# TensorE's loops over prompt tiles and feed forward chunks written out in a two-layer RWKV and pooling step

## What was changed

Three hardware loops in TensorE's program become Python loops, so that their bodies stand in the program once for each pass and every semaphore is compared with a constant. VectorE, ScalarE, GpSimd and SyncE keep their hardware loops. The function that turns a tile and a job's name into a job number now takes a whole number other than the last tile too.

```diff
@@ spot(i, name)
             if i is None:
                 return jv(name), 0
-            if isinstance(i, int):
+            if isinstance(i, int) and i == TILES - 1:
                 return J_LAST + LAST_JOBS.index(name), 0
             return J_WKV + WKV_JOBS.index(name), i
@@ run_pe(pe)
             pe.wait_ge(gsig_made, 2)
-            with pe.Fori(0, TILES - 1) as i:
+            for i in range(TILES - 1):
                 pe_tile(pe, i)
             pe_tile(pe, TILES - 1, last=True)
...
             pe_norm(pe, 1, J_N1)
-            with pe.Fori(0, CHUNKS) as i:
+            for i in range(CHUNKS):
                 pe_ffn(pe, 0, i)
             pe_norm(pe, 2, J_N2)
...
             pe_norm(pe, 3, J_N3)
-            with pe.Fori(0, CHUNKS) as i:
+            for i in range(CHUNKS):
                 pe_ffn(pe, 1, i)
             pe_norm(pe, 4, J_N4)
```

## The program it belongs to

```python
for i in range(DEPTH):                       # DEPTH = 2
    h = rmsnorm(x, norm_mix[i])
    if i % 2 == 0:                           # RWKV-7: r, k, v products, decay, gate,
        out, ... = rwkv7_time_mix(h, ...)    # a scan over tokens per head, then @ w_o
    else:                                    # causal means over 2, 4, 8, 16 tokens,
        out, ... = pool_mix(h, ...)          # then one product for each group
    x = x + out
    h = rmsnorm(x, norm_ffn[i])
    x = x + jnp.square(jax.nn.relu(h @ ffn_w1[i])) @ ffn_w2[i]   # 1024 -> 4096 -> 1024
y = rmsnorm(x, norm_final)
```

## Baseline

| what | value |
|---|---|
| median of three runs | 1521.79 us |
| the profiled execution, its own time | 1522.32 us |
| its span | 1520.3 us |
| TensorE matmul busy | 1438.9 us (95%) |
| TensorE weight load busy | 1383.5 us (91%) |
| VectorE busy | 713.3 us (47%) |
| ScalarE busy | 513.8 us (34%) |
| mean granted TensorE clock | 0.953 |

### Its profile

The page is one execution under the profiler, slowest core; times in us unless marked ns, Lnnn a source line. Parts: engine busy times, 40 slices in busy tenths (PEclk is TensorE's granted clock), DMA queues, the critical chain, the costliest instruction groups (busy, mean ns, idle before and its releaser), DMA issues.

```text
span 1520.3 us, 33819 instructions
## 1 busy us (share of the span) xinstructions
PE 1438.9 (95%) x14990; PEld 1383.5 (91%) x14990; DVE 713.3 (47%) x859; ACT 513.8 (34%) x661; POOL 29.2 (2%) x28
## 2 busy tenths in 40 slices
PE   5899998898999889999999999999499999999998
PEld 4899998898989885899999999999389999999998
DVE  7746257585762423744334234343774233343332
ACT  5433236363543334333223132132153123131234
POOL 0000001010110000000000000000000000000000
PEclk7999999999999759799999999999799999999999
DMA  5123300000030014022222222221222322223211
GB/s 153 56 84 103 98 1 3 4 3 4 3 58 4 9 41 116 28 84 84 87 85 97 92 83 83 83 83 55 69 71 89 106 83 83 83 83 104 85 60 59
DMA packets 108887, 100.90 MB, mean 66 GB/s; under 512 B 21552, under 2 KB 106872, under 8 KB 108786
## 3 DMA queue, kind: packets, MB, share of 16 engines
q1 hardware_dynamic: 108786, 99.36, 21.1%
HBM read 94.18 MB, written 5.18 MB: 65 GB/s over the span
## 4 chain that ended last, share of the span: by engine, by line
PE 61%; DVE 3%; issue 1%; ACT 1%; DMA 0%; ACTq 0%; DVEq 0%
PE ps L547 54%; PE ps L575 1%; DVE pool_sum L2015 1%; PE ps L561 1%; PE ps L912 1%; PE ps L879 1%; PE ps L1021 1%; PE ps L1020 1%; PE ps L1016 1%; PE ps L1004 0%; DVE r_all L1965 0%; DVE r_all L1960 0%; DVE xs_lo L1972 0%; DMA pool_state_rows<-in_state_pool 0%; DVE pool_diff L2021 0%
## 5 line engine op out<-in xcount | busy, mean ns | idle before, releaser
L547 PE MATMUL ps<-xs_hi,w_hi 128*128 128x272 f32 (+1 forms) x2656 | 555.4, 290 | 16.6 <-DVE xs_lo L1904 8.6
L547 PE MATMUL ps<-xs_hi,w_lo 128*128 128x272 f32 (+1 forms) x2656 | 552.9, 290 | 0.0
L547 PE MATMUL ps<-xs_lo,w_hi 128*128 128x272 f32 (+1 forms) x2656 | 551.0, 289 | 0.0
L547 PEld LDWEIGHTS ps<-xs_hi,w_hi 128*128 128x128 f32 (+1 forms) x2656 | 420.0, 189 | 20.4 <-issue 11.1
L547 PEld LDWEIGHTS ps<-xs_lo,w_hi 128*128 128x128 f32 (+1 forms) x2656 | 419.5, 189 | 0.5
L547 PEld LDWEIGHTS ps<-xs_hi,w_lo 128*128 128x128 f32 (+1 forms) x2656 | 416.4, 189 | 0.5
L1471 DVE TENSOR_TENSOR w_lo<-w_raw,w_hi 128x2048 fp32r<-128x2048 f32 (+1 forms) x83 | 188.7, 2273 | 165.0 <-ACT w_hi L1122 164.4
L1122 ACT ACTIVATE w_hi<-w_raw 128x2048 fp32r<-128x2048 f32 (+1 forms) x83 | 157.0, 1891 | 291.4 <-PE ps L547 286.0
L1822 DVE TENSOR_TENSOR x_res<-x_res,ps 128x544 f32<-128x544 f32 x64 | 46.1, 720 | 207.4 <-PE ps L547 207.4
L1285 ACT ACTIVATE square_tmp<-relu_tmp 128x544 f32<-128x544 f32 x64 | 42.2, 659 | 268.1 <-DVE relu_tmp L1816 268.1
L1816 DVE SCALAR_TENSOR_TENSOR relu_tmp<-ps,rstd 128x544 f32<-128x544 f32 x64 | 46.3, 723 | 130.0 <-PE ps L547 130.0
(11 more groups left out here) (314 smaller groups left out, 1409.8 us busy)
## 6 DMA issues: line engine op xcount, KB each, us to landing
w_raw<-in_ffn_w SPq DMA_DIRECT2D x64, 1024.0 KB, 5.2
w_raw<-in_rwkv_w_rkv SPq DMA_DIRECT2D x12, 1024.0 KB, 5.2
w_raw<-in_rwkv_w_o SPq DMA_DIRECT2D x4, 1024.0 KB, 6.3
x_rows<-in_x_prompt SPq DMA_DIRECT2D x4, 512.0 KB, 5.8
smp_state_rows<-in_state_wkv SPq DMA_DIRECT2D x8, 256.0 KB, 5.9
out_wkv_sample<-smp_state_out SPq DMA_DIRECT2D x8, 256.0 KB
out_y_prompt<-y_rows SPq DMA_DIRECT2D x4, 512.0 KB
w_raw<-in_rwkv_g SPq DMA_DIRECT2D x2, 640.0 KB, 6.0
```

Of the source, the lines that this page charges most:

```text
L547: mm = nc.tensor.matmul(bank(j, h)[0:w, 0:TH], wt[:, kw, c0:c0 + w], xt[:, kx, h * TH:(h + 1) * TH], start=(begins and n == 0 and wt is wh ...
```

## Forecast, written ahead of the run

The prediction took TensorE to bound the kernel around the change. Tile 1's 5.1 us and tile 2's 4.5 summed to about 9.6 us, so 1521.8 - 9.6 = 1512.2 us, with a range of 1507.5 to 1516.5.

## Timing with the edit

Faster: a run takes 0.52% less time than it did.

The changed kernel takes 1513.87 us (median of five runs, 1512.57 to 1515.54) beside 1521.79 us for the kernel before (five runs, 1520.71 to 1524.49): 7.9 us less, a ratio of 0.9948 with a 95% interval of 0.9935 to 0.996. The profiled executions differ a little more, 1512.9 us against 1522.32, with spans of 1510.8 and 1520.3 us.

A forecast was written before the change was run, and what follows sets the result against it.

The forecast's parts named there:

- The holes at the boundaries: Starts of prompt tiles 1 and 2: TensorE's wait after RT is the jump back's price, about 3.1 us at each.
- The slow start after a hole: First 64 matmuls after each hole, clock granted at 0.50: up to 2.8 us more in tile 1, 1.5 in tile 2.
- The feed forward worth nothing: Both feed forward loops: TensorE is already busy throughout near 777 us, so writing them out gains nothing.
- the price of the loop: Jumps back into tiles 1 and 2: about 3.1 us each, read from waits where the trace names only issue.
- VectorE's own jump: VectorE's kept loop: its jump back, hidden under TensorE's, may come to light at about 2.5 us a tile, leaving 1517.
- Straight code running dry: Written-out feed forward: 3 us lost in each of six later chunks would give about 1530 us; chance of slower 0.04.

## Review

### Why the prediction was right, and where it said too much

The main cause of the outcome: the tile loop's body was too long to stay with TensorE, so each of its two jumps back stood still for about 3 us while instructions were fetched, and the clock fell to half after it. Writing out the tiles alone took 1514.03 us beside 1524.32, the whole of the gain.

- **The holes at the boundaries.** The prediction took the wait between the end of VectorE's RT step and the first matmul of a tile, 3.2 and 3.0 us, as what the jump back costs, and put in 3.1 and 3.0. It fell to 0.15 us at both boundaries, a gain of 3.0 and 2.9 us. This term was right.
- **The slow start after a hole.** It expected 2.8 us for tile 1 and 1.5 for tile 2, less 0.8 us in tile 1 that TensorE would then wait for ScalarE. The slow start itself was as expected: over the first 64 matmuls tile 1 gained 2.80 us and tile 2 1.49. But at the first product (line 600) 1.73 and 0.85 us were left. The waits for ScalarE took about 1.1 us in tile 1, and about 0.6 in tile 2, where the prediction had put them at nothing. A hold of about the same length, three GpSimd operations that TensorE waits for ahead of tiles 1 and 2 in the changed kernel, with no jump, brought the slow matmuls back at one boundary (5.36 us instead of 3.84, at 0.54 of the clock) and not at the other. So the idle stretch can bring this second price, and not at every boundary.
- **A gain that it did not have.** In the state update late in a tile, between lines 753 and 763, the written-out tiles are 0.4 us shorter in tile 0 and 0.65 and 0.64 us in tiles 1 and 2; the looped tile 1 had a hole of 0.25 us there with no releaser but issue. The runs do not say what causes it.
- **The sum.** It forecast 9.6 us, 1512.2 in all. The spans of the profiled executions differ by 9.5 us and the medians by 7.9, at 1513.87 us. The tiles gave 10.2 us, of which 0.2 in tile 0; the other stages took some tenths back, and the runs of one kernel scatter by 3 to 4 us. From its first matmul to the end of the next RT, tile 1 went from 67.98 to 65.54 us and tile 2 from 67.16 to 65.55, 2.4 and 1.6 us against a net 2.0 and 1.5 in the prediction. That these came so close is partly luck: the wait for ScalarE that it left out in tile 2 and the gain in the state update that it did not know nearly cancel.
- **The feed forward worth nothing.** Right: 384.85 us for a layer before and after. But the step that read the jump as "the price of the loop" was too general. A loop as such has no such price; the length of its body does. The looped second chunk fetched no instructions. With two chunks in a body the same loop fetched 6 packets in 90 us of its second pass and stood still for 1.85 and 1.54 us, which made the two layers 3.9 us longer in all; the kernel took 1518.53 us beside 1522.74 for the kernel before, about half of the gain. In the other direction, a looped tile cut to 616 matmuls a pass started 0.3 us after TensorE fell idle with the jump still in place, while one of 820 matmuls kept holes of 3.63 and 3.06 us. The rows for this lay in the trace before: the instruction queue is empty through the second chunk and busy through every tile.
- **VectorE's own jump.** The prediction allowed 2.5 us a tile for it, a figure that no run shows. It did not come to light: after the change VectorE ends the last tile's work at 298.59 + 1.28 = 299.87 us and begins the next at 299.96, and its loop is still a loop.
- **Straight code running dry.** The strongest way to a slower time did not happen. Six packets a chunk were fetched behind the matmuls, and no hole appeared.

### What to carry to other kernels

Before writing a loop out, look at the instruction queue in its second pass: with no packets there, the body stays and the jump is free, and with packets in every pass the jump can cost a hole. Then look at the boundary itself: a wait of a few microseconds put down to issue, behind a releaser that is long done, is the price, and a half clock after it is a second one. Writing out the one loop that pays is enough, here one of three.

### What the runs showed of the hardware

- TensorE jumped back without fetching in bodies of 768 matmuls with 768 weight loads and of 616 with 616; it fetched again in bodies of 820 with 820, 1460 with 1460 and 1536 with 1536. The waits and register instructions of a body come on top and were not counted, so where the limit lies between the first and the third is open. In the Trainium skill, the page "Runtime: NRT & Kernel Launch", section "Instruction fetch mechanics", gives TensorE room for 2048 instructions, or 128 KiB. The shortest body that was fetched again has 1640 counted ones. Two written-out tiles brought 23 packets for 5840 counted instructions, 254 a packet, so that body is an estimated 6.5 packets of 16 KB, or 106 KB: what a loop may use was less than that room here.
- From the packet that moves ahead of a hole to the next matmul it took 2.8 to 3.2 us, in the tiles (3.06 and 2.98) and with two feed forward chunks in a body (3.21 and 2.83). How much of it shows as a hole depended on the matmuls still running: none in the tiles, 1.3 to 1.4 us in the feed forward.
- A looped pass fetches more than a straight one: from 305 to 405 us the looped tiles brought 19 packets, the written-out ones, which ran faster, 17; over the whole program 87 packets became 82 with the tiles alone written out.
- Idle stretches of the same length, 3.51 and 3.52 us, were followed once by half the clock and once by all of it.
